# A two-block transformer kernel: stage fences moved behind the first product, a norm's sums regrouped, router inputs made during the join

### What is the reference?

```python
x = first_block(...)                     # norms, wide projections, attention, a scan, cross attention, feed-forward
x = rmsnorm(x, norm_final)               # then at once the second block's first norm:
h = rmsnorm_2(x, norm1_g);  parts = split_cols(h @ w_in)      # two norms in a row
o_a = gated_delta_rule(...);  o_b = dsa_attention(...)        # top-k attention runs beside projections
x = x + (gate_a * (o_a @ w_proj_a) + gate_b * (o_b @ w_proj_b)) @ w_out
h = rmsnorm_2(x, norm2_g)                # hier_moe: router, then 2 of 16 experts for each token
glog = h @ w_rg + b_rg;  elog = h @ w_re + b_re               # 4 + 16 logits
x = x + sum(weight * expert(h));  out = rmsnorm_2(x, final_norm_g)
```

### What does the change do?

1. Between two projections, TensorE runs the first unit of the next stage before it waits for the fence; it waits only for the bank and for the operand's chunks. 2. The norm that is two norms in a row sums its squares on ScalarE and VectorE first, so that 8 one-column matmuls stand where 32 two-column ones stood; ScalarE squares each chunk twice. Its two steps on TensorE come at pieces 24 and 35 instead of 10 and 26. 3. Projections with such a norm use six banks for units, and the norm banks 6 and 7. 4. The router's squares and gained chunks are made chunk by chunk beside the second join; its logits come out as 20 x 512 in eight matmuls and are turned back; `xT` is turned behind the choice of experts and copied by ScalarE. 5. A running sum over the experts is one product and one reduction. 6. In the sparse attention, the products with the values stand first in the next step, and the first turning step counts for more in the schedule.

```diff
 def follow_on(self, following):
     self.next, following.ahead = following, 1
+    if following.plan[0]["j"].fresh is not None or following.pair_due is not None:
+        following.earlier = self
+def bank_left(self, pe, bank):
+    old = self.earlier
+    last = max(m for m in range(len(old.units)) if m % old.BANKS == bank)
+    on, count = old.units[last][:2]
+    pe.wait_ge(self.core.unit_stored[on], old.stored0[on] + count)
 # multiply(): first unit ahead of the fence
+if m == 0 and self.earlier:
+    self.bank_left(pe, bank)
+    if self.pair_due is not None:
+        pe.wait_ge(core.pair_made, self.pair_due)
...
+        if m == 0 and self.earlier:
+            core.begin(pe, self.stage_begins)
-    self.aside("pe", pe, self.pieces_before(k, u) + c + 1)
+    if m or c == j.kc - 1 or not self.earlier:
+        self.aside("pe", pe, self.pieces_before(k, u) + c + 1)
 # TokenScaleOfTwo
+for c in range(DC):
+    act.activation(self.sq_gained[:, c, :], self.src[:, c, :], ACT.Square, scale=self.gain[:, c:c + 1]).then_inc(squares, 1)
-for t in range(NT):
-    for c in range(DC):
-        mm = matmul(core.ps[:, 4, 2 * t:2 * t + 2], self.sq[:, c, t * P:(t + 1) * P], self.moving[:, c, :], ...)
+for n, sq in enumerate((self.sq, self.sq_gained)):
+    for t in range(NT):
+        mm = matmul(core.ps[:, 6, n * NT + t:n * NT + t + 1], sq[:, 0, t * P:(t + 1) * P], core.ones[:, 0:1], ...)
-PLACES = (10, 26, 34, 40, 44) + tuple(range(48, 48 + 8 * (DC + 1), 8))
+PLACES = (24, 35, 36, 40, 44) + tuple(range(48, 48 + 8 * (DC + 1), 8))
 # the second join, chunk by chunk
+def chunk_squared(act, c):
+    act.wait_ge(core.unit_stored["dve"], join["project"].stored0["dve"] + 2 * DC + c + 1)
+    act.activation(router_squares[:, c % 2, :], xT[:, c, :], ACT.Square).then_inc(squared_x.sem, 1)
+    act.activation(router_x[:, c, :], xT[:, c, :], ACT.Copy, scale=col["norm2_g_2"][:, c:c + 1]).then_inc(gained_x_made.sem, 1)
+def chunk_summed(dve, c):   # adds the squares of chunk c into router_sum
 # the router, TensorE
-(turn xT: 8 x 4 transposes) ; (logits: 4 x 8 matmuls of 20 columns)
+logits(range(5))                       # ps[0:20, 0, :] += wr[:, c, :].T @ gained_x[:, c, :]
+(4 one-column matmuls of router_sum)
+logits(range(5, DC)); turn_gained(range(2)); (4 transposes of wide_logits); turn_gained(range(2, 8))
 pe.wait_ge(*sel_made.at(1))
 ...
-core.keep_clock(1, 10)
+turn_x(range(2 * NT))
+core.keep_clock(1, 5)
 pe.wait_ge(*places_made.at(1))
 ...
-core.keep_clock(4, 7)
+core.keep_clock(4, 8)
 # the running sum over experts
-for n in (1, 2, 4, 8): copy; add
+dve.tensor_tensor(taken, upto, extra.unsqueeze(1).to_broadcast([P, EXPERTS, EXPERTS]), ALU.mult)
+dve.tensor_reduce(a, taken, AX.X, ALU.add)
 # program()
+if name == "pe" and "project" in st and st["project"].earlier:
+    st["project"].stage_begins = n
-if name != "sp":
+elif name != "sp":
     core.begin(eng, n)
```

More of the change, by code:

```diff
@@ L223, with __init__ @@
 class Beside:
-    def __init__(self, steps, costs=None, at=None, **engines):
-        self.steps, self.engines, self.at = steps, engines, at
+    def __init__(self, steps, costs=None, at=None, first=None, **engines):
+        self.steps, self.engines, self.at, self.first = steps, engines, at, first or {}
         self.done = dict.fromkeys(engines, 0)
@@ L235, in due @@
     def due(self, name, part, total):
+        if part < self.first.get(name, 0):
+            return 0
         if self.at:
@@ L259, in __init__ @@
         self.next, self.ahead, self.source_ahead, self.begun = None, 0, False, 0
+        self.earlier, self.stage_begins = None, None
+        self.pair_due = None
         self.third_early, self.pending = False, None
@@ L688, in vector, with __init__ @@
         dve.wait_ge(summed, self.n_summed + 2)
-        dve.tensor_copy(self.scale, core.ps[:, 5, :])
+        dve.tensor_copy(self.scale, core.ps[:, 7, :])
         dve.drain()
 class TokenScaleOfTwo:
[L698 to L701, removed]
+    def __init__(self, core, src, gain, sq, sq_gained, scale, diag, one, both, small):
+        self.core, self.src, self.gain, self.sq, self.sq_gained = core, src, gain, sq, sq_gained
+        self.scale, self.diag, self.one, self.both, self.small = scale, diag, one, both, small
+        self.n_squares, self.n_summed, self.n_var, self.n_root = core.norm_counts(2 * DC + 2, 2, 3, 2)
     def scalar(self, act, between):
@@ L707, in scalar @@
             act.activation(self.sq[:, c, :], self.src[:, c, :], ACT.Square).then_inc(squares, 1)
+        for c in range(DC):
+            act.activation(self.sq_gained[:, c, :], self.src[:, c, :], ACT.Square, scale=self.gain[:, c:c + 1])\
+                .then_inc(squares, 1)
         between(act)
@@ L716, in tensor @@
         if step == 0:
-            for t in range(NT):
-                for c in range(DC):
[L719 to L722, removed]
+            pe.wait_ge(squares, self.n_squares + 2 * DC + 2)
+            for n, sq in enumerate((self.sq, self.sq_gained)):
+                for t in range(NT):
+                    mm = core.nc.tensor.matmul(core.ps[:, 6, n * NT + t:n * NT + t + 1], sq[:, 0, t * P:(t + 1) * P],
+                                               core.ones[:, 0:1], start=True, stop=True)
             mm.then_inc(summed, 1)
@@ L732, in vector @@
         v, r, a = self.small
+        for n, sq in enumerate((self.sq, self.sq_gained)):
+            for first in (0, 4):
+                dve.wait_ge(squares, self.n_squares + DC * n + first + 4)
+                dve.tensor_tensor(sq[:, first:first + 2, :], sq[:, first:first + 2, :], sq[:, first + 2:first + 4, :],
+                                  ALU.add)
+            dve.drain()
+            dve.tensor_tensor(sq[:, 0:2, :], sq[:, 0:2, :], sq[:, 4:6, :], ALU.add)
+            dve.drain()
+            ins = dve.tensor_tensor(sq[:, 0, :], sq[:, 0, :], sq[:, 1, :], ALU.add)
+            if n:
+                ins.then_inc(squares, 2)
         between(dve)
-        sums = core.ps[:, 4, 0:2 * NT].rearrange("p (t n) -> p t n", n=2)
+        sums = core.ps[:, 6, 0:2 * NT].rearrange("p (n t) -> p t n", n=2)
         dve.wait_ge(summed, self.n_summed + 1)
@@ L805, in mixer_kernel @@
         two_gains = core.take(DC)
-        one_and_gain = core.take(DC, 2)
+        core.top += 2 * DC
         final_root = core.take(NT)
@@ L1098, in stage_attention @@
             places = (18, 26) + tuple(range(40, 40 + 8 * (DC + 1), 8))
-            first = project(jobs, params=park_x, start=(xP1, xT, DC, col["norm_mix"]),
+            first = project(jobs, params=park_x, banks=6, start=(xP1, xT, DC, col["norm_mix"]),
                             lead=dict(act=root1.scalar, dve=root1.vector),
@@ L1296, in stage_attention @@
             gates["pool"] = frame_pool
+            gates["project"].pair_due = normed1.chunk0 + DC
             core.top = above_q
@@ L2259, in stages_cross @@
                 start=(xP, xT, DC, col["norm_cross"]), lead=dict(act=root.scalar, dve=root.vector),
-                beside=Beside(2, at=(18, 26), pe=root.tensor))
+                beside=Beside(2, at=(18, 26), pe=root.tensor), banks=6)
             queries["project"].begun = DC - 1
@@ L2379, in stages_ffn @@
             ffn = Project(core, jobs, start=(hP, xT, DC, col["norm_ffn"]),
-                          lead=dict(act=root.scalar, dve=lead_vector), beside=Beside(2, at=(18, 26), pe=root.tensor)).programs()
+                          lead=dict(act=root.scalar, dve=lead_vector), beside=Beside(2, at=(18, 26), pe=root.tensor), banks=6).programs()
             ffn["project"].begun = DC - 1
@@ L2457, in stages_second @@
             core.top = r_at
-            roots = TokenScaleOfTwo(core, xT, core.take(DC, T), one_and_gain, core.take(T), core.take(NT, P), final_root,
+            roots = TokenScaleOfTwo(core, xT, col["norm_final"], core.take(DC, T), cv, core.take(T), core.take(NT, P), final_root,
                                     core.take(NT), [core.take(NT) for _ in range(3)])
@@ L2657, in stages_second @@
                     lambda eng, i, u, acc, r: eng.activation(zt[:, u, i * 256:(i + 1) * 256], acc[:, 0:256], ACT.Silu))],
-                beside=Beside(CONV, costs=[6, 1] + [3] * 12 + [1] * 3 + [1] * 5 + [3] + [1.5] * 4,
+                beside=Beside(CONV, costs=[6, 1] + [3] * 12 + [1] * 3 + [1] * 5 + [3] + [1.5] * 4, first=dict(pe=18),
                               pe=conv_tensor, act=conv_scalar, dve=conv_vector))
@@ L2693, in stages_second @@
             second["pool"] = rot_pool
+            second["project"].pair_due = normed.chunk0 + DC
             yield first
@@ L2749, in stages_second @@
             cost.append(1)
+            pieces = 2 * 8 * DC
+            rest = sum(cost[len(FS):])
+            cost[0:len(FS)] = [n * rest / (pieces - DC - len(FS) + 1) for n in [DC] + [1] * (len(FS) - 1)]
             index_of = {step[1:]: n for n, step in enumerate(s for s in table if s[0] == "score")}
@@ L2770, in probs_tensor @@
             def probs_tensor(pe, b, scored):
```

(133 more changed lines are left out.)

64 lines of the change are left out of this document (21 added, 43 removed).

### What does the profiler show before the change?

How to read it: one execution, slowest core, us unless ns; L and a number is a source line. 1 busy time by engine, 2 the same in 40 slices (tenths; PEclk the granted TensorE clock), 3 DMA queues, 4 the chain that set the end, 5 groups by cost and what they waited for, 6 DMA issues and landing times.

```text
span 2331.2 us, 32550 instructions
## 1 busy us (share of the span) xinstructions
PE 2213.8 (95%) x12005; PEld 1858.1 (80%) x12005; DVE 1401.4 (60%) x2174; ACT 1080.8 (46%) x1863; POOL 346.5 (15%) x431
## 2 busy tenths in 40 slices
PE   7999999999999999999999999999989999989997
PEld 6888788888888888688888888987768887857774
DVE  6756446777777655653343445658646657466665
ACT  4455536666667434532232324654333345345652
POOL 1000001211111000000000001952324440011001
PEclk9999999999999999999999989999999999999999
DMA  5313332322223522232232224032010005369995
GB/s 201 114 60 39 90 97 74 89 63 75 61 62 131 187 86 90 93 99 98 91 107 92 95 69 127 19 118 66 25 46 1 1 27 191 147 238 407 417 405 192
DMA packets 169179, 273.23 MB, mean 117 GB/s; under 512 B 9865, under 2 KB 142297, under 8 KB 159193
## 3 DMA queue, kind: packets, MB, share of 16 engines
q1 hardware_dynamic: 164585, 255.22, 32.5%
q0 software_dynamic: 4464, 16.25, 1.9%
HBM read 240.00 MB, written 31.46 MB: 116 GB/s over the span
## 4 chain that ended last, share of the span: by engine, by line
PE 81%; DVE 6%; ACT 5%; DVEq 3%; issue 2%; POOL 1%; DMA 1%; POOLq 1%; ACTq 0%; SPq 0%
PE ps L184 20%; PE ps L186 19%; PE ps L185 19%; PE ps L3804 3%; PE ps L3219 1%; ACT pair L372 1%; PE ps L3202 1%; PE ps L1166 1%; PE ps L1703 1%; PE ps L1725 1%; PE ps L3768 1%; PE ps L2800 1%; PE ps L3170 1%; DVE pair L378 1%; ACT pair L1771 1%
## 5 line engine op out<-in xcount | busy, mean ns | idle before, releaser
L186 PE MATMUL ps<-pair,pair 128*128 128x512 f32 (+1 forms) x2216 | 798.4, 360 | 0.0
L184 PE MATMUL ps<-pair,pair 128*128 128x512 f32 (+1 forms) x1960 | 726.0, 370 | 22.6 <-POOLq L173 6.8
L185 PE MATMUL ps<-pair,pair 128*128 128x512 f32 (+1 forms) x1960 | 725.0, 370 | 0.0
L186 PEld LDWEIGHTS ps<-pair,pair 128*128 128x128 f32 x2216 | 422.1, 190 | 63.0
L184 PEld LDWEIGHTS ps<-pair,pair 128*128 128x128 f32 x1960 | 374.7, 191 | 81.5 <-issue 28.3
L185 PEld LDWEIGHTS ps<-pair,pair 128*128 128x128 f32 x1960 | 374.2, 191 | 63.5 <-issue 7.5
L378 DVE TENSOR_TENSOR pair<-ring,pair 128x2048 fp32r<-128x2048 f32 x95 | 218.7, 2302 | 163.2 <-ACT pair L372 163.0
L372 ACT ACTIVATE pair<-ring 128x2048 fp32r<-128x2048 f32 x102 | 194.8, 1910 | 215.6 <-PE ps L186 206.4
L1937 DVE SCALAR_TENSOR_TENSOR arena<-arena 128x512 f32<-128x512 f32 x128 | 98.0, 766 | 21.5 <-issue 12.2
L184 PE MATMUL ps<-pair,ring_rounded 128*128 128x512 f32 x256 | 102.1, 399 | 3.3 <-DVE ring_rounded L1925 2.2
L184 PE MATMUL ps<-part,pair 128*128 128x512 f32 x256 | 101.0, 395 | 0.5 <-POOLq L173 0.5
(11 more groups left out here) (556 smaller groups left out, 3834.8 us busy)
## 6 DMA issues: line engine op xcount, KB each, us to landing
ring<-in_w_in SPq DMA_DIRECT2D x54, 1024.0 KB, 6.5
arena<-in_w_exp_down SPq DMA_DIRECT2D x23, 1024.0 KB, 10.8
ring<-in_w_up SPq DMA_DIRECT2D x16, 1024.0 KB, 5.6
ring<-in_w_down SPq DMA_DIRECT2D x16, 1024.0 KB, 5.2
ring<-in_w_exp_gate SPq DMA_DIRECT2D x16, 1024.0 KB, 8.7
ring<-in_w_exp_up SPq DMA_DIRECT2D x16, 1024.0 KB, 10.9
expert_results<-arena SPq DMA_DIRECT2D x22, 512.0 KB, 11.4
ring<-in_w_in SPq DMA_DIRECT2D x16, 512.0 KB, 6.0
```

The costliest lines, as they stand in the source:

```text
L184: nc.tensor.matmul(out, lhs[1], rhs[0], start=start, stop=False)
L185: nc.tensor.matmul(out, lhs[0], rhs[1], start=False, stop=False)
L186: return nc.tensor.matmul(out, lhs[0], rhs[0], start=False, stop=stop)
```

### What were the times without the change?

| | |
|---|---|
| time, median of 3 runs | 2330.27 us (2327.22 to 2330.62) |
| the profiled execution, its span | 2332.92 us, 2331.2 us |
| TensorE busy | 2213.8 us, 95% |
| VectorE busy | 1401.4 us, 60% |
| ScalarE busy | 1080.8 us, 46% |
| GpSimd busy | 346.5 us, 15% |
| chain that ended last, TensorE's share | 81% |
| DMA, mean | 117 GB/s |

### What was expected?

TensorE was taken to bound the kernel nearly everywhere, through idle time, instructions and low clock. Fences 8 us, double norm 12 us and router 7 us summed to 27 us, giving 2303 us, between 2293 and 2316.

### Faster or slower?

Change in run time: -1.0%.

The changed kernel takes 2306.05 us (median of four runs, 2302.89 to 2307.48) against 2330.44 us of the kernel before beside it. The ratio is 0.9895, with an interval of 0.9879 to 0.9911: 24.4 us faster. Its profiled execution has a span of 2303.9 us, against 2331.2 us. These spans lie 27.3 us apart, since the kernel before was profiled in an execution above its median.

The account below looks back on a forecast made before the run.

Parts of the forecast that it names:

- 12 us for the double norm: Two-column sums: 6.9 us from eight matmuls replacing 32, up to 4.6 us of clock, 2.2 us wait; counted as 12 us.
- 8 us for the fences: TensorE's waits behind GpSimd's and VectorE's drains: a first unit of some 5 us covers most, 8 us of 9.9.
- 7 us for the router: Serial chain from 2021.98 to 2067.85: its first 12.3 us shrink to about 6 us, running sum gives 0.5 us.
- the sparse attention, counted as nothing: Sparse attention: its reorder was counted as nothing.
- The shorter running sum: Router: the shorter running sum gives 0.5 us, within the 7 us counted there.
- The listing of the rows: Router: the listing stays, as do the choice of experts and the gather.
- The extra steps on ScalarE and VectorE: Join: these extra steps fit into the two engines' idle time.
- The prediction's way to a slower kernel: Late join or norm stores, lower clock into first experts; extra waits eat all gain: 2338 us; chance of slower 0.04.

Follow-up runs that it names:

- both parts put back: Changed kernel with the sparse attention's old order: value products last in their step and one step earlier, turning steps at old cost; 2309.18 us, ratio 0.9902.

### Why was the prediction right, and which of its terms were not?

The forecast was 2303 us in a range of 2293 to 2316 us; 2306.05 us was measured against 2330.44 us before. The total was right, in part by luck: of its three terms, 12 us for the double norm held, 8 us for the fences and 7 us for the router were too large (they gave 3 to 6 and 4 to 5), and the sparse attention, counted as nothing, gave about 6 us that made up for both. The main cause is the double norm: its projection gave 15.6 of the 27.3 us between the two profiled spans, and with its old sums alone put back 11 to 12 us of them came back.

**The double norm's term held, and so did its mechanism.** It was counted as 12 us: narrow matmuls that go, clock lost behind them, and a wait. The projection fell from 94.8 to 79.2 us. With the 32 two-column matmuls put back it took 90.2 us (old places of the two steps) and 91.0 us (new places), so the sums alone are 11.0 to 11.8 us. At the old places about 7 us are their own time (9.0 us against 1.85 us), and the rest is the wait of 2.15 us and slow products. At the new places the wait is gone, but the sums themselves take 11.6 us, at a granted clock of 0.60, and slow products follow; so with the old sums the later step by itself gives nothing. The other 4.6 us of this stage are 1.4 us of fence and about 3 us of clock, an estimate from the granted clock of 0.93 before and 0.96 with the sums put back, which is 6.6 us and 3.6 us of the stage. Part of that may be chance: behind the same wait of 2.15 us for the second step the granted clock over 10 us was 0.83 in the kernel before and 1.00 with the sums put back.

**The fence was counted as 8 us and gave 3 to 6.** The step that failed: "I count 8 us of the 9.9", which takes each wait that goes for time that is won. The waits did go, from 9.9 to 1.5 us; the time did not all come. With the fence alone put back, the feed-forward, double-norm and gates' stages were 1.3, 1.4 and 2.9 us longer, and the cross stage (cross projection and attention) 2.8 us shorter. There the early unit brings TensorE to the norm's sums 1.36 us before the squares are added up, and behind that new wait the clock fell in five of the six runs that have it. The stage took 75.6 to 76.8 us in these five and 74.0 us in the sixth, where the clock stayed at 1.00; without the early unit it took 74.0 us as well. So the early unit gains nothing there at best. Over the four stages that is 2.8 us, or 5.6 us without the cross stage; the gates' share of it is the least sure, since that stage lay between 164.5 and 167.2 us in four runs of the same code.

**The router was counted as 7 us and gave 4 to 5 by these traces.** The step that failed: "the last chunk's squares, sums, three wide logits, a copy and four transposes remain, about 6 us". The first five logits were taken to run during the join. They don't: they are the first instructions of the router's own stage, behind its fence, so all eight stand on the chain, 4.45 and 2.68 us, with the sums (0.98 us) and a turning of two tiles (1.02 us) between and behind them. The time from the router's first matmul to the logits' first use fell from 12.4 us only to 9.6 us; without the 4.45 us of the first five logits it would, by an estimate, have been 5.2 us. The shorter running sum gave 0.4 us (19.6 us of VectorE's chain became 19.2 us), near the 0.5 us that were counted. The listing of the rows, counted as staying, gave 0.9 us: 2.88 us at a granted clock of 0.64 in both traces of the old router, 1.96 us at 1.00 in the changed kernel. From the router to the end it was 305.0 us, 309.2 us before, and 310.4 us with the old router put back; six runs of the new router lay between 303.3 and 305.9 us.

**The sparse attention was counted as nothing and gave about 6 us.** This step failed too: the prediction sets the reorder at nothing and gives no reason. What it leaves out: between two steps lie pieces of the gates' projection, and at the head of the next step the value products meet a finished store, where at the end of the same step they waited for it; that is read from the code, and what was measured is the wait. It fell from 6.3 us to 1.5 us; with both parts put back the stage took 171.9 us, with the value order alone 175.7 us, in the changed kernel 165.7 us (164.5 to 167.2 us in four runs of that code). Not all of that is won: TensorE's waits for ScalarE in the same attention grew from 2.8 us before, and 3.9 us with both parts put back, to 4.9 us. The clock has a part too. Over the 10 us behind each of the three waits for the store it was 0.83 all three times with the value order alone put back, 0.83 twice and 1.00 once in the kernel before, and 0.66 once and 1.00 twice with both parts put back.

**The extra steps on ScalarE and VectorE cost nothing that shows**, as forecast: the second join took 92.8 us before and 92.4 us after, and the double norm's stage has TensorE busy for 78.94 of 79.2 us. The prediction's way to a slower kernel, late stores and slow first experts that eat all of it, did not come.

**Some of the difference isn't the change's.** Between 283 and 311 us the code is the same in both, and the same wait of 2.48 us for VectorE precedes the products; the changed kernel's trace lost 1.6 us there to the clock (1.00 before, 0.94 after). The same wait stands in all eight traces, and the clock fell behind it in four of them. First the kernel before, then the changed one:

```profile
283.40:310.40 27.00, 25.33 (x118) 21.24 (x119) 13.70 (x26) 21.43 (x31) 0.00 (x0) 1.00 0.01 3
```

```profile
282.90:311.50 28.60, 27.03 (x118) 22.43 (x119) 13.80 (x27) 21.39 (x31) 0.00 (x0) 0.94 0.01 3
```

Left open: how much of the 4.6 us beside the sums is owed to six banks, which weren't tried alone; whether the new weights of the turning steps help the attention's new order; and what the changed kernel loses to its new wait in the cross projection on average.

### What carries over to other kernels?

Look for narrow matmuls on the engine that bounds the kernel: 32 of them with two columns cost 11 to 12 us here, 7 us by their own time and the rest by a lower clock in and behind them and, at one of two places, by a wait of 2.15 us. A few additions on idle engines and 8 matmuls of one column took their place, for 1.9 us of TensorE's time; one matmul took about as long as before (0.23 us against 0.28 us), so it is the count that went down. Before you count a wait as time to be won, follow the engine to its next wait: work started early arrives early at the next thing that isn't ready. And when work is said to move ahead of a stage, check on which side of the fence its first instruction stands.

### What did the hardware show that was not expected?

TensorE's clock fell behind narrow matmuls as it did behind waits. With the two-column sums put back at piece 24 of the double norm's projection, TensorE was busy for all of 11.5 us and the granted clock of that stretch was 0.60; it was 0.76 over the 9.2 us of the same sums in the kernel before, and 0.79 over 9.0 us with them put back at piece 10. Over the whole projection the granted clock was 0.92 to 0.96 in all three runs with the two-column sums and 1.00 in all five with the one-column sums. The router's 20-column logits agree: 0.81 and 0.67 in two traces with TensorE busy throughout, against 1.00 over the 512-column logits that replaced them. Whether it is the few columns or something else about these matmuls wasn't tested.

The products behind the sums at piece 24 started 0.43 us apart, at the lower of the two levels (1.2 and 2.4 GHz), and 0.23 us apart at the higher one. The Trainium skill gives, under "TensorE: Matmul & The Clock Gate", "Wait — 56ns, not 53.3ns?", 426.7 ns for 512 columns on the cold array and 215.7 ns on the warm one; the trace agrees with the first and has 227 ns for the second.

The fall is not the same in every execution. Behind one and the same wait of 1.35 to 1.38 us in the cross projection, with the same instructions, the granted clock from that projection to the end of the cross attention was 1.00 in one run (74.0 us), 0.98 in two (75.6 us) and 0.96 in three (76.7 or 76.8 us). Behind a wait of 2.48 us near the start, the same in all eight runs, the granted clock over 10 us was 0.83 in four of them and 1.00 in the other four. The Trainium skill says, under "TensorE: Matmul & The Clock Gate", "What's actually happening", that the number of slow matmuls at a kernel's start varies from run to run; no start was compared here, and what varies here is the fall in the middle of a kernel. So one trace's low stretch is no evidence of what a change does, even with a wait in front of it; the fall has to come in run after run with one form and stay away with the other, as it does for the two-column sums (three of three, against none of the five with one-column sums).
